# Computing the later modulation columns with TensorE matmuls in place of VectorE dot products

## What was changed

Groups 0 to 23 stay as they are. Groups 24 to 63 are computed as ten blocks of four groups. A block's weights (1024x512, 2 MB in memory, turned to bf16 by a GpSimd-queue load in two halves) go into the room of the staging tiles; 32 matmuls with one moving column, the bf16 silu of `c` with features on partitions, leave four columns in bank 7 of PSUM, and one small VectorE addition puts in the bias and writes `mod`. Blocks are computed after the odd steps 3 to 21, and each asks for the block two further on. A small input `cT` is loaded on the SP queue behind the first four modulation tiles, and its silu stands ahead of that of `crep` on ScalarE. The host lays the weights out anew.

```diff
--- before.py
+++ after.py
@@ -179,7 +179,9 @@
     dram = lambda name, shape, kind: nc.dram_tensor(name, shape, F32, kind=kind).ap()
     xT_d = dram("xT", [128, 8, S], "ExternalInput")
     crep_d = dram("crep", [128, D], "ExternalInput")
-    modT_d = dram("modT", [64, 128, D], "ExternalInput")
+    modT_d = dram("modT", [24, 128, D], "ExternalInput")
+    modW2_d = dram("modW2", [10, 128, 8, 512], "ExternalInput")
+    cT_d = dram("cT", [128, 8], "ExternalInput")
     vecs_d = dram("vecs", [128, 120], "ExternalInput")
     wA_d = dram("wA", [8, 128, 8, 512], "ExternalInput")
     wAo_d = dram("wAo", [8, 128, D], "ExternalInput")
@@ -199,6 +201,8 @@
         der = sb("der_sb", [128, 64], F32)
         derb = sb("derb_sb", [128, 32], BF16)
         shbc = sb("shbc_sb", [128, 8, 128], BF16)
+        cTs = sb("cT_sb", [128, 8], F32)
+        scb = sb("scb_sb", [128, 8], BF16)
         NSTG = 4
         wch = sb("wch_sb", [128, 2, 8, 512], BF16)
         wo = sb("wo_sb", [128, 2, D], BF16)
@@ -209,7 +213,9 @@
         scratch = sb("scratch_sb", [128, 38000], BF16)
         ps = st.enter_context(nc.psum_tensor("ps", [128, 8, 512], F32))
         cv = Carve(scratch)
-        stage = cv.alloc([NSTG, D], F32)
+        stage_raw = cv.alloc([1, NSTG * D * 2], BF16)[:, 0, :]
+        stage = stage_raw.bitcast(F32).rearrange("p (a b) -> p a b", a=NSTG)
+        modw = stage_raw.rearrange("p (a k n) -> p a k n", a=2, k=8)
         junk = cv.alloc([1, D], F32)[:, 0, :]
         cu = cv.alloc([2, S + 2], F32)
         csb = cv.alloc([2, TT], F32)
@@ -258,7 +264,7 @@
 
         def mod_dma():
             j = mod_next[0]
-            if j >= 64:
+            if j >= 24:
                 return
             if j == 16:
                 for t_ in range(1, NTT):
@@ -302,6 +308,38 @@
 
         for j_ in range(2):
             wload(wA_d, wAo_d, j_, j_)
+
+        Q.op("sp", lambda e: e.dma_start(out=cTs[:], in_=cT_d), writes=["cTs"], dma="ct")
+        Q.op("act", lambda e: e.activation(out=scb[:], in_=cTs[:], func=AF.Silu), reads=["cTs"], writes=["scb"])
+
+        m2_dma_i = [0]
+        m2_pe_i = [0]
+
+        def m2_dma():
+            i = m2_dma_i[0]
+            if i >= 10:
+                return
+            m2_dma_i[0] += 1
+            a = i % 2
+            for h in range(2):
+                Q.op("pool", lambda e: e.dma_start(out=modw[:, a, 4 * h:4 * h + 4, :], in_=modW2_d[i, :, 4 * h:4 * h + 4, :]),
+                     writes=["stage%d" % (2 * a), "stage%d" % (2 * a + 1)], dma="mw%d" % a)
+
+        def m2_compute():
+            i = m2_pe_i[0]
+            if i >= 10:
+                return
+            m2_pe_i[0] += 1
+            a = i % 2
+            for g in range(4):
+                for kc in range(8):
+                    Q.op("pe", lambda e: e.matmul(ps[:, 7, 8 + g:9 + g], lhsT=modw[:, a, kc, g * 128:(g + 1) * 128], rhs=scb[:, kc:kc + 1],
+                                                  start=(kc == 0), stop=(kc == 7)),
+                         reads=["stage%d" % (2 * a), "stage%d" % (2 * a + 1), "scb"], writes=["ps7"], inc=(kc == 7 and g == 3))
+            j0 = 24 + 4 * i
+            Q.op("dve", lambda e: e.tensor_tensor(out=mod[:, j0:j0 + 4], in0=ps[:, 7, 8:12], in1=vecs[:, j0:j0 + 4], op=ALU.add),
+                 reads=["ps7", "vecs"], writes=["mod%d" % (j0 // 8)])
+            m2_dma()
 
         Q.op("act", lambda e: e.activation(out=crep[:], in_=crep[:], func=AF.Silu), reads=["crep"], writes=["crep"])
 
@@ -461,17 +499,17 @@
                             mod_reduce()
                         if it == 1:
                             mod_finish(2, 3)
+                            m2_dma()
+                            m2_dma()
                         wload(wA_d, wAo_d, 2 + it, 2 + it)
-                    else:
-                        for _ in range(2):
-                            mod_reduce()
+                    elif it % 2 == 1:
+                        m2_compute()
                     it += 1
                 pend[0] = (jp, tt, rr[0], rr[1])
         outproj_A(*pend[0])
         dbg_dump("A", xT[:], out_d, [("x", c, t) for c in range(8) for t in range(4)])
-        while mod_done[0] < 64:
-            mod_reduce()
-        mod_finish(3, 8)
+        while m2_pe_i[0] < 10:
+            m2_compute()
         gmod(GMKV, 32, 1, 4)
         gmod(GMB, 48, 2, 6)
         shiftbf(8, 24, 3)
@@ -981,7 +1019,9 @@
                  b_mod_w, b_mod_b, b_norm_g, b_w_qz, b_w_out, final_norm_g):
     f = lambda a: np.asarray(a, np.float32)
     modW = np.concatenate([f(a_mod_w)[0], f(kv_mod_w), f(b_mod_w)[0]], axis=1)
-    modT = np.ascontiguousarray(modW.T.reshape(64, 128, D))
+    modT = np.ascontiguousarray(modW.T.reshape(64, 128, D)[0:24])
+    w2 = modW[:, 3072:].reshape(8, 128, 10, 512)
+    modW2 = np.ascontiguousarray(w2.transpose(2, 1, 0, 3))
     modb = np.concatenate([f(a_mod_b)[0], f(kv_mod_b), f(b_mod_b)[0]])
     vecs = np.zeros((128, 120), np.float32)
     vecs[:, 0:64] = modb.reshape(64, 128).T
@@ -997,7 +1037,7 @@
     wcat = np.concatenate([wkv, wqz], axis=2)
     wB = np.ascontiguousarray(wcat.transpose(3, 1, 0, 2, 4).reshape(8, 128, 8, 512))
     wBo = np.ascontiguousarray(f(b_w_out)[0].reshape(8, 128, D))
-    return dict(modT=modT, vecs=vecs, wA=wA, wAo=wAo, wB=wB, wBo=wBo)
+    return dict(modT=modT, modW2=modW2, vecs=vecs, wA=wA, wAo=wAo, wB=wB, wBo=wBo)
 
 
 def kernel(x, c, a_mod_w, a_mod_b, a_norm_g, a_w_in, a_conv_w, a_w_out, kv_mod_w, kv_mod_b, kv_norm_g, w_kv,
@@ -1011,6 +1051,7 @@
         m = dict(shared)
         m["xT"] = np.ascontiguousarray(x[b].T.reshape(8, 128, S).transpose(1, 0, 2))
         m["crep"] = np.ascontiguousarray(np.broadcast_to(c[b][None, :], (128, D)))
+        m["cT"] = np.ascontiguousarray(c[b].reshape(8, 128).T)
         in_maps.append(m)
     nc = build_nc(debug=_DEBUG)
     res = run_bass_kernel_spmd(nc, in_maps, core_ids=list(range(NB)))
```

## The program it belongs to

```python
def modulation(c, w, b, n):
    m = jax.nn.silu(c) @ w + b
    return jnp.split(m, n, axis=-1)

def modulated_norm(x, g, shift, scale):
    return rmsnorm(x, g) * (1.0 + scale[:, None, :]) + shift[:, None, :]

# layer A: shift, scale, gate = modulation(c, a_mod_w, a_mod_b, 3)      3 x 1024 columns
h = modulated_norm(x, norm_g, shift, scale)
b_gate, c_gate, u, z = jnp.split(h @ w_in, 4, axis=-1)
y = b_gate * causal_dwconv(c_gate * u, conv_w) * jax.nn.silu(z)
x = x + gate[:, None, :] * (y @ w_out)
# K and V: kv_shift, kv_scale = modulation(c, kv_mod_w, kv_mod_b, 2)    2 x 1024 columns
# layer B: shift, scale, gate = modulation(c, b_mod_w, b_mod_b, 3)      3 x 1024 columns
```

## The kernel as it stood

| what | value |
|---|---|
| time, two runs | 1648.93 and 1706.19 us, median 1677.56 us |
| the profiled execution's own time | 1650.98 us |
| its span, slowest core (core 5) | 1649.4 us |
| spans of the eight cores | 1633.8 to 1649.4 us |
| mean granted TensorE clock of the cores | 0.870 to 0.889 |
| TensorE matmul busy | 1212.2 us, 73% |
| VectorE busy | 1080.8 us, 66% |
| ScalarE busy | 970.8 us, 59% |
| GpSimd busy | 81.2 us, 5% |

### Its profile

The page is one execution under the profiler, slowest core; times in us unless marked ns, Lnnn a source line. Parts: engine busy times, 40 slices in busy tenths (PEclk is TensorE's granted clock), DMA queues, the critical chain, the costliest instruction groups (busy, mean ns, idle before and its releaser), DMA issues.

```text
span 1649.4 us, 23580 instructions; the slowest of 8 cores (1633.8 to 1649.4 us)
## 1 busy us (share of the span) xinstructions
PE 1212.2 (73%) x6496; PEld 489.0 (30%) x6496; DVE 1080.8 (66%) x2035; ACT 970.8 (59%) x1475; POOL 81.2 (5%) x87
## 2 busy tenths in 40 slices
PE   0135677867688568978887987887897896896674
PEld 0012232333333133333332332342342342342121
DVE  1646567676654668777767766776777777767454
ACT  2022211111111528968968968977977978978894
POOL 1011011121111000000000000000000000000000
PEclk9567789888999879998999998897898998899877
DMA  8983134253030001001001001001001000000112
GB/s 198 223 233 99 51 77 115 77 115 102 8 57 1 1 1 22 6 1 33 1 1 33 1 1 33 1 1 33 1 1 33 1 1 8 1 1 1 52 51 102
DMA packets 24861, 73.40 MB, mean 45 GB/s; under 512 B 2080, under 2 KB 2080, under 8 KB 24736
## 3 DMA queue, kind: packets, MB, share of 16 engines
q1 hardware_dynamic: 17824, 50.92, 10.2%
q0 software_dynamic: 6912, 20.97, 7.5%
HBM read 84.47 MB, written 8.39 MB: 56 GB/s over the span
## 4 chain that ended last, share of the span: by engine, by line
PE 53%; DVE 21%; issue 10%; ACT 7%; DMA 5%; POOL 1%; SPq 1%; DVEq 1%; ACTq 0%; POOLq 0%
PE ps L121 53%; DVE scratch_sb L121 11%; DVE xT_sb L121 7%; ACT scratch_sb L121 6%; DMA scratch_sb<-modT 5%; DVE xn_sb L121 2%; DVE wch_sb L121 1%; POOL scratch_sb L121 1%; SPq L121 1%; ACT sq_sb L121 1%; DVEq L117 1%; ACT lnt_sb L121 0%; ACT L121 0%; ACTq L117 0%; ACT rstd_sb L121 0%
## 5 line engine op out<-in xcount | busy, mean ns | idle before, releaser
L121 ACT ACTIVATE scratch_sb<-ps 128x512 bf16<-128x512 f32 (+4 forms) x896 | 574.0, 713 | 108.1 <-PE ps L121 104.1
L121 DVE TENSOR_TENSOR scratch_sb<-scratch_sb 128x512 bf16<-128x512 bf16 (+3 forms) x608 | 248.0, 423 | 176.9 <-ACT scratch_sb L121 155.6
L121 PE MATMUL ps<-xn_sb,wch_sb 128*128 128x512 bf16 x1280 | 314.0, 395 | 58.1 <-DVE xn_sb L121 30.5
L121 PE MATMUL ps<-scratch_sb,cst_sb 128*128 128x512 bf16 (+3 forms) x1216 | 311.7, 377 | 59.9 <-ACT scratch_sb L121 57.5
L121 PE MATMUL ps<-scratch_sb 64*128 64x512 bf16 (+7 forms) x1408 | 286.2, 393 | 89.5 <-DVE scratch_sb L121 61.7
L121 DVE SCALAR_TENSOR_TENSOR xT_sb<-ps,mod_sb,xT_sb 128x512 f32<-128x512 f32 x384 | 268.8, 741 | 98.7 <-PE ps L121 98.0
L121 ACT ACTIVATE scratch_sb<-scratch_sb 128x1024 bf16<-128x1024 bf16 (+2 forms) x320 | 305.9, 956 | 0.0
L121 ACT ACTIVATE scratch_sb<-ps,scratch_sb 128x512 f32<-128x512 f32 x96 | 65.7, 684 | 226.7 <-PE ps L121 220.1
L121 PEld LDWEIGHTS ps<-xn_sb,wch_sb 128*128 128x128 bf16 x1280 | 121.6, 101 | 219.3 <-issue 99.5
L121 PE MATMUL ps<-scratch_sb,wo_sb 128*128 128x512 bf16 x384 | 136.2, 412 | 68.4 <-DVE xT_sb L121 39.7
L121 PEld LDWEIGHTS ps<-scratch_sb 128*64 128x64 bf16 (+2 forms) x1408 | 86.9, 102 | 317.0 <-issue 298.4
(11 more groups left out here) (41 smaller groups left out, 562.6 us busy)
## 6 DMA issues: line engine op xcount, KB each, us to landing
scratch_sb<-modT SPq DMA_DIRECT2D x64, 512.0 KB, 5.4
xT_sb<-xT SPq DMA_DIRECT2D x4, 2048.0 KB, 29.4
wch_sb<-wB POOLq DMA_DIRECT2D x16, 512.0 KB, 5.2
outT<-xT_sb SPq DMA_DIRECT2D x4, 2048.0 KB, 7.2
wch_sb<-wA POOLq DMA_DIRECT2D x8, 512.0 KB, 8.5
scratch_sb<-wA POOLq DMA_DIRECT2D x8, 512.0 KB, 7.4
wo_sb<-wBo POOLq DMA_DIRECT2D x8, 256.0 KB, 4.1
wo_sb<-wAo POOLq DMA_DIRECT2D x4, 256.0 KB, 9.7
```

Source lines behind the costliest of these rows:

```text
L121: ins = getattr(e, name_)(*a_, **k_)
```

## A guess before measuring

The prediction took layer A to be bound by a chain from TensorE to VectorE and GpSimd and back. 26 - 3 - 6 = 17 us off the profiled 1651 us gave 1634 us, range 1618 to 1654 us.

## On the chip

New time over old: 0.9961, so close to no change.

The changed kernel took 1641.89 us in the median against 1649.13 us before. The ratio is 0.9961, with a 95% interval of 0.9947 to 0.9975: 0.4% faster, some 6.4 us.

What follows compares the result with a forecast made beforehand.

Steps and rivals of the forecast that it cites:

- 26 us of gain in layer A: In layer A, removing modulation reductions was to save 8.4 us in each of two pairs and 4.6 us at each of two changes.
- 3 us for the new matmuls: In layer A, ten blocks of one-column matmuls would cost 10 us if none hides; 3 us was counted, bank 7 waits included.
- 6 us at the start: At the kernel's start, the silu of `crep` waits for `cT`; the first reduction slips by up to 10 us, 6 us counted.
- the sum: Over the whole kernel, 26 - 3 - 6 = 17 us less than the 1651 us of the profiled execution.
- two changes of pair: In layer A, last tile plus change to the next pair of chunks: 4.6 us less at each change that has reductions.
- the first pair: In layer A's first pair of chunks, no gain was expected, as its tiles wait for the normalization on ScalarE.
- the one from layer A to the end of the kernel: From layer A to the kernel's end, the 17 us was taken off the whole 1651 us, giving 1634 us.

## Review

### Why the prediction was wrong

The prediction was 1634 us, 17 us less than before, as 26 us of gain in layer A, less 3 us for the new matmuls, less 6 us at the start. Measured were 6.4 us by the ratio. The sign was right and 1641.89 us lay inside the range of 1618 to 1654 us, but the gain was less than half of the forecast.

**Layer A came out nearly as forecast.** It ended 15.5 us earlier in the median of the cores, where the sum said 17 us.

- The gain from the reductions, read from the one pair of chunks that had none, was put at 26 us: 8.4 us in the second and in the third pair, from the first matmul to the last tile, and 4.6 us in each of two changes of pair. From a pair's first full matmul to the second group of matmuls of its last tile, within 1 us of the points of the forecast, the two pairs fell by 7.9 us (79.7 to 71.8) and 7.5 us (79.9 to 72.4) in the median of the cores, the two changes by 3.4 us (28.2 to 24.8) and 4.2 us (29.0 to 24.8): together 23.0 us, net of the new blocks.
- The new blocks were put at 3 us. Between the same points the second and third pair, with blocks, now take 71.8 and 72.4 us and the fourth, without, 73.3 us; the two changes with a block take 24.8 us each and the last one, without, 24.3 us. So hardly 1 us of cost shows, although the matmuls take 9.4 us in all. New is also a wait on GpSimd, whose queue issues the blocks' loads between its products: on the slowest core it stood 66.7 us in layer A for loads of blocks to land before it went on. What that costs was not run.
- In the first pair nothing was expected. It took 2.5 us more up to its last tile (127.2 to 129.7 us) before its change of pair gave 3.4 us; the fourth pair took 1.0 us more (72.3 to 73.3), the last change 1.2 us less (25.5 to 24.3). The sum had none of these, and their causes were not run.
- At the start, 6 us were put down for the silu of `crep`, which now waits for `cT` behind the large loads of its queue. It was 4.8 us. With the load of `cT` put first, layer A's matmuls began at 75.6 us again, 75.7 us before the change. The Trainium skill (DMA: Bandwidth & Descriptors, Queues, rings and completion order) says that on each DMA engine the descriptors of a ring are consumed in order. The traces agree: behind the loads of `x` and four modulation tiles `cT` landed at 37.9 us, put ahead of them at 5.6 us.

**The step that failed is the one from layer A to the end of the kernel.** The sum took 17 us off the whole time, as if layer B kept its length. It put the later layer at no change without giving a reason. Layer B took 1068.8 us in place of 1060.4 us, and that 8.4 us is the main cause of the small result. Its operations and its order are untouched, and ScalarE and VectorE are busy for as long as before. What differs is the TensorE clock: 244.4 us of layer B at 1.2 GHz in place of 220.4 us. A pair of heads with 13 to 15 us at the lower level takes 123.1 us in the median, one with 26.5 to 28 us takes 126.3 us, in any of the kernels that were run; six such pairs in a row took 745.1 us before and 754.1 us after. Over 64 cores in eight profiles the length of layer B grows by 0.26 us for each us at the lower clock (correlation 0.90), which would be 6.2 us of the 8.4 us. That the clock makes the length is read from these pairs and cores; no run changed the clock alone, and with a pause of 2 us ahead of it layer B of the kernel before took 2.1 us more with 9.7 us less at the lower clock. The Trainium skill (TensorE: Matmul & The Clock Gate, Terms) puts the penalty at half of the time at half rate, which gives an estimate of 12 us for these 24 us; the measurement, 8.4 us, decides, and it is less. TensorE is busy for 80% of layer B on the slowest core; that the other engines on the chain hide the rest is argued, not shown.

**Not all of this is the change's own work.** With 120 one-element VectorE instructions put at the very start of the changed kernel, where VectorE has nothing to do, layer B took 1064.9 us, 3.9 us less than in the change; layer A was 3.9 us shorter too, and the kernel took 1634.12 us, ratio 0.9907 (0.9890 to 0.9925), in 4 runs that agree within 3.5 us. All the work of the change is still in it. With the same instructions at the start of the kernel before, layer B took 1066.5 us in the profiled execution, 6.1 us more, but the time stayed where it was, ratio 1.0009 (0.9991 to 1.0026). So with the padding in both, layer B of the change is not the longer one, and the quotient of the two ratios to the kernel before, 0.9907 / 1.0009 = 0.9898 (of two sets of runs), is the one per cent that had been forecast. That it meets the forecast so closely is in part luck: beside the unpadded kernel before, the padded change began layer B 19.4 us earlier, more than the 17 us of the sum, and took 4.5 us longer in it. The unpadded kernel before had the shortest layer B of the eight programs profiled, and the change moved away from it.

What else was tried for layer B's length: with the tiles of layer B put back to their old addresses it stayed at 1068.3 us, so the addresses are out. With the layer begun 2 us later by a pause it took 1062.5 us in the kernel before and 1068.9 us in the changed one.

What stays open is by which path a few instructions on VectorE move the clock of TensorE several hundred microseconds later. VectorE showed single stalls, mostly of 0.2 to 0.35 us, at places that are the same on all eight cores of a program and others in another program, and the padding moved these; that they tip the clock is argued, not shown. The changed kernels had 1064.9 to 1072.0 us, the unchanged ones 1060.4 to 1066.5 us, so that a part of the 8.4 us that does belong to the change, such as TensorE's 320 more matmuls in its program, is not excluded.

### What to carry to other kernels

Read the worth of a removal from a stretch of the same kernel that does without it; here the layer that was changed came within 10% of the forecast. Then ask of the stages that are not changed whether their length is fixed: where TensorE's granted clock falls again and again for short times, a stage can come out longer or shorter with an edit elsewhere (here 1060.4 to 1072.0 us, 1.1%, in eight programs with the same layer B), and a gain of that size has to be read stage by stage, on all cores, with the time at the lower clock beside it, and in more than one execution. A small load that the first operation needs goes ahead of the large ones on its queue: here that gave back 4.8 us.

### What the runs showed of the hardware that was not expected

Cores that run one program fall into few courses of the clock: in the change, six cores had 238 to 253 us at the lower clock in layer B and took 1067.8 to 1071.8 us, two had 224 and 228 us and took 1063.5 and 1063.8 us. Before, seven of eight took 1059.4 to 1060.6 us. The six full pairs of heads come in steps: five cores had 744.8 to 745.1 us before and five 754.0 to 754.2 us after, the others 747.1 to 753.5 us. Instructions that write one element and end at 5 us went with a layer B that was 3.9 us shorter in the changed kernel and, in one execution, 6.1 us longer in the kernel before. And VectorE's short stalls stand mostly a multiple of 128 of its instructions apart, on all cores alike.
